# x and the first W tile ahead of the last adaLN quarter, and first projections by channel blocks

**Profile.** The page is one execution under the profiler, slowest core; times in us unless marked ns, Lnnn a source line. Parts: engine busy times, 40 slices in busy tenths (PEclk is TensorE's granted clock), DMA queues, the critical chain, the costliest instruction groups (busy, mean ns, idle before and its releaser), DMA issues.

```text
span 651.9 us, 8481 instructions; the slowest of 8 cores (640.3 to 651.9 us)
## 1 busy us (share of the span) xinstructions
PE 578.9 (89%) x3110; PEld 497.3 (76%) x3110; DVE 528.7 (81%) x911; ACT 309.2 (47%) x516; POOL 316.6 (49%) x195
## 2 busy tenths in 40 slices
PE   4669989999979989859979999999999999999870
PEld 3239768969979978854757698898998988989850
DVE  1543989889978899978788668888888888888877
ACT  2024565169688877986023633333443444334330
POOL 0025678914880351140032385666556665675452
PEclk8559989999998999989979999999999999999985
DMA  8999695011331242237741453433433344344401
GB/s 236 319 316 306 192 282 224 16 66 66 124 111 60 71 159 65 66 106 220 288 174 34 161 185 108 138 121 134 157 127 131 130 130 153 112 139 146 161 2 64
DMA packets 23482, 94.53 MB, mean 145 GB/s; under 512 B 2704, under 2 KB 2832, under 8 KB 21136
## 3 DMA queue, kind: packets, MB, share of 16 engines
q1 hardware_dynamic: 22432, 90.31, 42.1%
q10 hardware_dynamic: 1008, 3.67, 1.9%
HBM read 92.92 MB, written 1.05 MB: 144 GB/s over the span
## 4 chain that ended last, share of the span: by engine, by line
DVE 47%; PE 26%; ACT 10%; DMA 9%; issue 6%; POOL 2%; SPq 1%; DVEq 0%; ACTq 0%; POOLq 0%
DVE work L1460 25%; PE ps L533 11%; DVE work L1442 7%; PE ps L704 5%; DMA work<-x_win 5%; PE ps L666 4%; DVE work L1133 2%; PE ps L651 2%; ACT work L847 2%; ACT work L991 2%; DMA work<-w_ada 2%; DVE work L1176 2%; DVE work L1166 2%; ACT work L840 2%; PE ps L574 1%
## 5 line engine op out<-in xcount | busy, mean ns | idle before, releaser
L1502 POOL TENSOR_TENSOR ring<-work,ring 128x1024 fp32r<-128x1024 f32 x82 | 201.6, 2470 | 204.7 <-ACT ring L777 162.9
L533 PE MATMUL ps<-x,ring 128*128 128x384 f32 (+1 forms) x1344 | 247.5, 342 | 2.6 <-POOL ring L1502 1.4
L533 PEld LDWEIGHTS ps<-x,ring 128*128 128x128 f32 x1344 | 237.8, 189 | 14.6 <-POOL ring L1502 6.7
L1460 DVE SCALAR_TENSOR_TENSOR work<-ps,work 128x252 f32<-128x252 f32 (+1 forms) x352 | 167.2, 480 | 36.4 <-ACT work L991 26.2
L533 PE MATMUL ps<-x,keep 128*128 128x260 f32 (+2 forms) x864 | 115.5, 294 | 6.5 <-DVE work L1133 5.7
L533 PEld LDWEIGHTS ps<-x,keep 128*128 128x128 f32 x864 | 112.3, 192 | 8.6 <-issue 7.6
L777 ACT ACTIVATE ring<-work 128x1024 fp32r<-128x1024 f32 x82 | 84.0, 1049 | 27.8 <-DMA work<-w_mix 17.0
L1523 POOL TENSOR_SCALAR work<-work,mod 128x260 f32<-128x260 f32 x64 | 53.6, 853 | 53.5 <-DMA work<-x_slot 53.5
L747 PE MATMUL ps<-ring,x 128*128 128x512 f32 x264 | 67.3, 405 | 8.3 <-POOL ring L1502 7.6
L747 PEld LDWEIGHTS ps<-ring,x 128*128 128x128 f32 x264 | 48.9, 192 | 24.6 <-issue 14.1
L1120 DVE SCALAR_TENSOR_TENSOR work<-ps,pars,work 128x384 f32<-128x384 f32 x100 | 55.2, 608 | 0.8
(11 more groups left out here) (148 smaller groups left out, 575.8 us busy)
## 6 DMA issues: line engine op xcount, KB each, us to landing
work<-w_up SPq DMA_DIRECT2D x44, 512.0 KB, 3.4
work<-w_ada SPq DMA_DIRECT2D x32, 512.0 KB, 9.0
work<-w_mix SPq DMA_DIRECT2D x24, 512.0 KB, 7.7
work<-w_down SPq DMA_DIRECT2D x22, 512.0 KB, 3.9
work<-x_slot SPq DMA_DIRECT2D x8, 1040.0 KB, 6.1
work<-w_ada SPq DMA_DIRECT2D x8, 1024.0 KB, 19.6
work<-gate ACTq DMA_DIRECT2D x7, 512.0 KB, 3.7
work<-rows SPq DMA_DIRECT2D x2, 1024.0 KB, 5.3
```

The lines of the kernel that those rows point to most:

```text
L533: mm = pe.matmul(dst, w[:, a, k * P:(k + 1) * P], x[:, b, k, lo:lo + n], start=k == 0 and i == 0, stop=k == KT - 1 and i == 2)
L1460: v.scalar_tensor_tensor(out=part, in0=z_of(p, s)[:, dr:dr + OWN // GRID_W, at:at + w], scalar=tap_w[:, p, s, k:k + 1], in1=part, op0=ALU. ...
L1502: g.tensor_tensor(hi[:, 1], land[LAND_OF[i]], hi[:, 0].bitcast(F32), ALU.subtract)\
```

**Timings so far.**

- median of 3 runs: 652.21 us
- the profiled execution's own time: 653.74 us
- its span, slowest core (core 0): 651.9 us
- spans of the 8 cores: 640.3 to 651.9 us
- PE busy: 578.9 us (89%)
- DVE busy: 528.7 us (81%)
- ACT busy: 309.2 us (47%)
- POOL busy: 316.6 us (49%)
- mean granted TensorE clock, core 0: 0.934
- stretch 0 to 41 us of core 0: PE busy 24.92 us, granted clock 0.62, DMA share 0.93
- stretch 41 to 67 us of core 0: PE busy 22.42 us, granted clock 0.81, DMA share 0.90

**Reference program.**

```python
# x (1, 2048, 1024), c (1, 1024), w_ada (1024, 6*1024), w_in (1024, 2048), conv width 512
sh1, sc1, g1, sh2, sc2, g2 = jnp.split(silu(c) @ w_ada + b_ada, 6)
h = x * (1.0 + sc1) + sh1
cv, cg, rx, rg = jnp.split(h @ w_in, [512, 1024, 1536])
u = cv * sigmoid(cg)                      # convolution group
u = dwconv1d(u, conv_w, conv_b, 15, 15)   # 31 taps
y_cv = silu(layer_norm(u))
y_rg = (rglru_forward + rglru_backward)(dwconv1d(rx, 4 taps)) * gelu(rg)
m = concat(y_cv, y_rg) @ w_out
x = layer_norm(alpha * x + g1 * m)
x = layer_norm(alpha * x + g2 * conv_ffn(x * (1.0 + sc2) + sh2))
```

**Modification.** The order of the loads changes: the second half of x and the first weight tile now stand ahead of the last quarter of `w_ada0`, not behind it or beside it. On TensorE the turning of a quarter moves to the start of the next quarter; blocks 0 to 3 of the first cg projection run before the matmuls of the last quarter, blocks 4 and 5 right behind them, blocks 0 to 5 of the first cv projection behind the last turning, and blocks 6 and 7 of both at the end. On ScalarE the copy of a quarter's rows goes ahead of the split of the blocks of the quarter before, and `rows_copy(0)` goes ahead of `high(10)`.

```diff
--- before.py
+++ after.py
@@ -401,7 +401,7 @@
         FIRST_CONV = CONV_AHEAD + 2 * (MAIN_K + 1 - CONV_AHEAD)
         SIDES_USED = 2 * (MAIN_K + 1) + 2 * (MAIN_K // 2) + 2
         WARM_UP = 11
-        WIN_AT = (1, 3)
+        WIN_AT = (1, 2)
 
 
         block = cx.enter_context(nc.Block())
@@ -449,9 +449,9 @@
                 elif i in WIN_AT:
                     h = WIN_AT.index(i)
                     ks = slice(h * KT // 2, (h + 1) * KT // 2)
+                    if h == 1:
+                        weights(0)
                     s.dma_start(x_raw[WINDOW][:, ks], x_win[:, ks]).then_inc(win_in[h], 16)
-                else:
-                    weights(0)
             weights(1)
             weights(2)
             ada(0)
@@ -523,10 +523,10 @@
         def _(pe):
             PASSES = ((0, 0), (0, 1), (1, 0))
 
-            def columns(dst, t, x, lo, n, ready=None):
+            def columns(dst, t, x, lo, n, ready=None, ks=range(KT)):
 
                 w = split_of(t)
-                for k in range(KT):
+                for k in ks:
                     if ready is not None:
                         ready(k)
                     for i, (a, b) in enumerate(PASSES):
@@ -551,16 +551,29 @@
 
                 return slice(j * (P // QUAD), (j + 1) * (P // QUAD))
 
+            def window_split(k):
+                pe.wait_ge(win_lo, k + 1)
+
+            def first_columns(kind, bank, ks):
+                pe.wait_ge(*low_done(AT[(kind, 0)]))
+                return columns(ps[:, bank, 0:WCOLS], (kind, 0), x_split[WINDOW], 0, WCOLS, window_split, ks)
+
             for i in range(N_CHUNK):
+                if i >= 1:
+                    turn_chunk(i - 1)
+                if i == N_CHUNK - 1:
+                    first_columns(W_CG, CG_BANK, range(2 * CK))
                 for k in range(KT):
-                    if i >= 1 and k == KT // 2:
-                        turn_chunk(i - 1)
                     if k % (KT // 2) == 0:
                         pe.wait_ge(ada0_in[i][2 * k // KT], 16)
                     mm = pe.matmul(ps[quad(k % QUAD), i, :], silu_pad[:, k, :], ada0[:, i, k, :], start=k < QUAD,
                                    stop=k >= QUAD)
                 mm.then_inc(ada0_mm, 1)
+            first_columns(W_CG, CG_BANK, range(2 * CK, 3 * CK))
             turn_chunk(N_CHUNK - 1)
+            first_columns(W_CV, U_BANK[0], range(3 * CK))
+            first_columns(W_CG, CG_BANK, range(3 * CK, KT)).then_inc(cg_mm, 1)
+            first_columns(W_CV, U_BANK[0], range(3 * CK, KT)).then_inc(cv_mm, 1)
 
             def row_part(c, h):
 
@@ -584,19 +597,13 @@
                                    start=True, stop=True)
                 mm.then_inc(row_cols, 1)
 
-            def window_split(k):
-                pe.wait_ge(win_lo, k + 1)
-
-            for g in range(GT):
+            for g in range(1, GT):
                 pe.wait_ge(*low_done(AT[(W_CG, g)]))
-                if g >= 1:
-                    pe.wait_ge(cg_out, g)
-                columns(ps[:, CG_BANK, 0:WCOLS], (W_CG, g), x_split[WINDOW], 0, WCOLS,
-                        window_split if g == 0 else None).then_inc(cg_mm, 1)
+                pe.wait_ge(cg_out, g)
+                columns(ps[:, CG_BANK, 0:WCOLS], (W_CG, g), x_split[WINDOW], 0, WCOLS).then_inc(cg_mm, 1)
                 pe.wait_ge(*low_done(AT[(W_CV, g)]))
                 columns(u_ps(g, 0, WCOLS), (W_CV, g), x_split[WINDOW], 0, WCOLS).then_inc(cv_mm, 1)
-                if g >= 1:
-                    row_part((g - 1) // 2, (g - 1) % 2)
+                row_part((g - 1) // 2, (g - 1) % 2)
             for g in range(GT):
                 pe.wait_ge(*low_done(AT[(W_RG, g)]))
                 if g == 0:
@@ -857,17 +864,26 @@
             a.activation(silu_c[:], silu_c[:], ACT.Silu).then_inc(silu_done, 1)
             a.wait_ge(prep, 2)
             a.activation(sp[:, 1], sp[:, 0], ACT.Exp, scale=-1.0).then_inc(prep_exp, 1)
-            for i in range(N_CHUNK):
+            def chunk_rows(i):
                 a.wait_ge(ada0_mm, i + 1)
                 a.activation(ada_rows[:, i * 2 * CHUNK:(i + 1) * 2 * CHUNK], ps[:, i, :], ACT.Copy)\
                  .then_inc(ada_rows_out, 1)
-                if i == N_CHUNK - 2:
-                    high(0)
-                elif i == N_CHUNK - 1:
-                    high(1)
+
+            def window_high(i):
                 for k in range(CK * i, CK * (i + 1)):
                     a.wait_ge(win_ready, 2 * (k + 1))
                     a.activation(x_split[WINDOW][:, 0, k], x_raw[WINDOW][:, k], ACT.Copy).then_inc(win_hi, 1)
+
+            chunk_rows(0)
+            chunk_rows(1)
+            window_high(0)
+            chunk_rows(2)
+            high(0)
+            window_high(1)
+            window_high(2)
+            chunk_rows(3)
+            high(1)
+            window_high(3)
             high(2)
             high(3)
             for g in range(GT):
@@ -877,9 +893,9 @@
                 if g >= 2:
                     a.wait_ge(u_out, g - 1)
                 a.activation(sg[g % 2], ps[:, CG_BANK, 0:WCOLS], ACT.Tanh, scale=0.5).then_inc(cg_out, 1)
-                high(4 + 2 * g)
                 if g == GT - 1:
                     rows_copy(0)
+                high(4 + 2 * g)
                 if g >= 1:
                     side_taps(g - 1)
                 high(5 + 2 * g)
```

**Outcome.** Run time went down by 0.71%.

The changed kernel takes 649.38 us (median of 8 runs, 646.3 to 651.44) against 653.72 us (8 runs, 651.71 to 655.67) of the kernel before, measured together. The ratio is 0.9929, with a 95% interval of 0.9909 to 0.995: 0.7% faster, about 4.6 us by the ratio and 4.3 us by the two medians.

What follows compares the result with a forecast made beforehand. TensorE would get some 6 us ahead, but nearly gapless VectorE gains only its waits, less a later start: net about 4 us, passed on by later VectorE-paced stages, giving 648.0 us, range 644.5 to 652.5.

Steps and rivals of the forecast that it cites:

- the main way: TensorE gets some 6 us ahead through earlier projections and an early row copy; VectorE passes on net about 4 us.
- The first projections: TensorE's head: 36 of 48 matmuls no longer wait for the last two x blocks; group ends 2.2 to 3.2 us earlier.
- The last quarter lands when x did: Head loads: no fewer bytes are moved, so the last of adaLN quarter and x still lands near 41 us.
- a later last quarter: Head of TensorE: early matmuls at a cold clock delay the last quarter's own; dependent splits come up to 1.5 us later.
- The row copy: ScalarE's copy ahead of a weight split: 2.4 us of TensorE wait go, and perhaps 1.5 us of slow matmuls.
- VectorE can't take all of it: Convolution: nearly gapless VectorE gains only waits of 2.17 and 2.16 us, perhaps 1 to 2 us more; net about 4.
- later start: VectorE's convolution: the copy of u it needs sits behind a weight tile whose load is pushed back up to 1.5 us.
- The way to the slower side: Delayed loads push the convolution's start back 3 us or more, VectorE stays the limit, gains vanish: about 653.5 us.

**Why the prediction was right, and which of its steps missed.**

The prediction was 648.0 us from 652.2, about 4 us faster, and the change made the kernel 4.6 us faster (ratio 0.9929, interval 0.9909 to 0.995). The direction, the size and the main way were right: TensorE gains from projections that start earlier and from a copy that no longer waits, and VectorE passes on only a part. Several steps on the way came out otherwise, and that the sum still fits is in part luck.

**The main cause.** The change lets TensorE reach the end of its part of the stage, where it turns rows into columns, 5.7 us earlier (122.87 us and not 128.55, in the mean of the cores). VectorE, which runs the convolution beside it, waited 6.52 us before the change between its first tap and its split of the next block of x, and 0.80 us after. Of the 6.52 us 2.7 were waits for TensorE and 2.7 waits for a ScalarE instruction that itself waited for TensorE; 0.5 were for GpSimd and 0.6 for ScalarE's copy of `u`. Against this VectorE starts 2.1 us later, so its split comes 3.75 us earlier (129.80 against 133.55), and from there to the end both kernels take 512 us. TensorE's lead has two sources of like size, and with either alone more than half of the time is lost: with the row copy moved in the kernel before and nothing else the ratio was 0.9973 (1.8 us; TensorE 1.4 us earlier), with the whole change except that the row copy was put back it was 0.9966 (2.2 us; TensorE 1.95 us earlier), with both 0.9929.

**The first projections.** The prediction let 36 of the first 48 matmuls run before the last two blocks of x are split, and the last 12 after that, at 50.8 to 51.8 us, so that these 48 end 2.2 to 3.2 us earlier. The end came out 3.5 us earlier (VectorE takes the first convolution input at 53.62 us in the mean and not at 57.17), near the forecast, but by another way. The last two blocks were split at 49.05 us in the mean (50.09 before), so not later but earlier: the x of blocks 4 and 5 lands earlier, and ScalarE's copy of the last quarter's rows, which stands behind the split of these two blocks in both kernels, no longer waits for it. And only 18 matmuls ran ahead, because the cv projection needs the low part of weight tile 1, which became ready at 46.1 us in the mean after a wait of 1.9 to 2 us. The wait for a weight tile, which the forecast did not have, set the resumption, and the blocks of x did not. The remaining run starts at 46.13 us in the mean, 0.55 us later than the run of 96 did, and lasts 16.45 us and not 20.51: the 96 end 3.5 us earlier (62.58 and not 66.09). With the same loads and the same order on ScalarE but the projections whole, the 96 ended at 66.31 us and the gain was the row copy's alone (ratio 0.9972).

**The last quarter lands when x did.** That held: the two transfers swapped places, and the last one is there at about 40.6 us in the mean in both kernels. But the reason given for a later last quarter, the matmuls put in front of it, was wrong. The last quarter's own matmuls ended at 42.04 us in the mean and not at 39.95, because the quarter is now the transfer that lands last: on seven of the eight cores they wait for its second half, and with the projections left whole, so that no projection matmul stood in front, they ended no earlier, at 43.03 us.

**The row copy.** ScalarE's copy that frees the accumulator for the next row product stood behind the split of a weight tile that was still landing. The forecast was 2.4 us of wait and 1.5 us of slow matmuls, read on the slowest core. On that core it was so: the wait of 2.43 us went, and the row product took 1.85 us and not 3.44. In the mean the stretch from the second row product to the third shrank from 12.70 to 11.15 us, and that to the fourth from 6.88 to 6.26: 2.2 us together, not 3.9. The mis-sized term was taken from one core; cores 1, 3 and 7 had next to no such wait. With the copy put back into the changed kernel the stretch was 13.20 us, so the head's lead alone does not remove the wait; core 1 then waited 4.01 us.

**VectorE can't take all of it.** That was the right judgement, and its terms came close: waits won 5.7 us (forecast 4.3 and 1 to 2 more), later start 2.1 us (forecast up to 1.5), net 3.75 us (forecast about 4). TensorE's lead before this step was forecast as some 6 us and came out at 5.7, but as 3.5 and 2.2 us where the forecast had 2.2 to 3.2 and 3.9: one term too small and one too large, and that they cancel is luck. The start is late because the copy of `u` stands behind the split of a tile whose load waits for GpSimd's work on earlier tiles. Taking the first copy of `u` out of there started VectorE 5.5 us earlier and left the time as it was (ratio 0.994), since the next copy then waited behind the next tile; with two copies taken out the split came 2.1 us earlier, and the ratio 0.9915 can't be told from 0.9929.

**The way to the slower side** was a start of the convolution delayed by 3 us or more with VectorE the limit. The delay was 2.1 us, and there were 6.5 us of waits in which to absorb it, so it did not come to that.

**What to carry to other kernels.**

When a producer is made earlier, count the consumer's waits between its first and last use (6.5 us here): they are the most that can be won, and a later start (2.1 us here) must be counted against them. An in-order engine that does small copies for others and also waits for loads should do the copies first, as the row copy shows (1.8 us by itself); but a copy that is freed may only uncover the next one, so follow the wait and not the instruction. When two loads swap places, ask what now lands last and who waits for it. Read a wait on several cores before it is priced: here the slowest core had all of it and three cores next to none.

**What the runs showed of the hardware that was not expected.**

The matmuls that were put ahead run at TensorE's slow clock, but they don't spare the later ones much of it. The busy times by stretch on core 0, before (columns: us; busy us and instructions of PE, PEld, DVE, ACT, POOL; granted clock; DMA share; GB/s):

```profile
34.90:41.00 6.10, 5.58 (x24) 2.17 (x24) 0.00 (x0) 0.23 (x1) 2.35 (x1) 0.50 1.00 306
...
46.30:49.80 3.50, 3.50 (x11) 3.38 (x12) 2.89 (x10) 0.69 (x2) 1.51 (x1) 0.50 1.03 321
...
91.40:94.90 3.50, 3.43 (x17) 0.79 (x17) 3.29 (x7) 2.83 (x6) 1.70 (x1) 0.55 1.06 286
```

and after:

```profile
34.70:38.90 4.20, 4.17 (x16) 3.77 (x20) 3.82 (x13) 0.99 (x2) 0.00 (x0) 0.58 0.99 326
38.90:42.90 4.00, 3.99 (x30) 2.30 (x28) 0.01 (x1) 1.54 (x2) 0.45 (x1) 1.00 0.67 237
...
44.80:61.30 16.50, 16.46 (x78) 15.97 (x78) 4.37 (x12) 6.33 (x9) 8.71 (x4) 0.90 0.99 318
```

Before, the clock is at 0.50, the level of 1.2 GHz, from 34.9 us on, through the wait of TensorE from 40.5 to 44.6 us, and still through the first 4.1 us of the projections, up to 50.4 us. After, 12 projection matmuls take 4.13 us (0.344 us each) in the earlier stretch, and from about 38.2 us the clock is at 1.00, 2.4 GHz, so that the last quarter's own matmuls take 1.95 us and not twice 1.93. But TensorE then pauses from 42.9 to 44.84 us, and the clock is at 0.50 again from 45.1 to 48.5 us: the run of 78 has 3.4 us at the low level where the run of 96 had 4.1. The third row product of before, behind its wait of 2.43 us, runs at 0.55 and takes 3.44 us; at 1.00 it takes 1.85. The Trainium skill says, in "TensorE: Matmul & The Clock Gate", section "What's actually happening", that the default state is throttled and activity releases it. The trace agrees in part: after the change the clock rose while the 12 matmuls ran without a pause and fell behind the next pause. But before, TensorE was busy with the quarters' row products and their turning for 5.58 of the 6.10 us from 34.9 to 41.0 us, and the clock stayed at 0.50 throughout.

ScalarE never passed the row copy ahead of the split that waited for its tile: with the copy put back, it stood idle for the 3.90 us up to 88.20 us on core 1, though the copy's input had been ready since TensorE's second row product (75.08 us and 1.92 us long). The Trainium skill, same page, section "Architectural detail: the array is 16× 32×32, not 1× 128×128", says that the queues of ScalarE and VectorE are strict FIFO; the trace agrees, 3.90 us at a stretch.

The landing of the loads varied between the cores: in the kernel before, the split behind which the row copy stands began between 85.0 and 89.4 us, and the third row product between 87.60 and 91.47 us on the eight cores, though all run the same program. A wait near the edge of a landing is then there on some cores and not on others.
